# A fused two-block transformer kernel: sums by token tile at the end of the experts, an earlier evacuation of heads and a split low-rank product in the gated layer

**Trace summary.** The page is one execution under the profiler, slowest core; times in us unless marked ns, Lnnn a source line. Parts: engine busy times, 40 slices in busy tenths (PEclk is TensorE's granted clock), DMA queues, the critical chain, the costliest instruction groups (busy, mean ns, idle before and its releaser), DMA issues.

```text
span 1854.7 us, 30390 instructions
## 1 busy us (share of the span) xinstructions
PE 1799.0 (97%) x11077; PEld 1564.8 (84%) x11077; DVE 1248.9 (67%) x1702; ACT 1082.4 (58%) x1556; POOL 72.9 (4%) x74
## 2 busy tenths in 40 slices
PE   6999999999999989999999999999999999999998
PEld 3997788788878779799989899988789998989997
DVE  5677776899989967665567665556575556756554
ACT  6546666577778747654454554455564445765443
POOL 2000000100000000000000000010100001000000
PEclk8899999999999999999999999999999999999999
DMA  8655754399999943365555566644455555335552
GB/s 339 141 167 205 252 179 132 121 345 367 352 338 375 353 162 134 115 214 183 191 173 191 169 209 191 191 160 148 137 182 190 187 190 183 129 122 192 189 187 77
DMA packets 104328, 373.67 MB, mean 201 GB/s; under 512 B 12968, under 2 KB 13552, under 8 KB 104226
## 3 DMA queue, kind: packets, MB, share of 16 engines
q1 hardware_dynamic: 101010, 362.29, 57.0%
q0 software_dynamic: 3216, 9.97, 2.3%
HBM read 369.06 MB, written 3.15 MB: 201 GB/s over the span
## 4 chain that ended last, share of the span: by engine, by line
PE 88%; DVE 6%; ACT 3%; issue 1%; DMA 1%; POOL 0%; SPq 0%; DVEq 0%; POOLq 0%; ACTq 0%
PE work L1423 54%; PE acc L1423 33%; DVE s_wlo L777 2%; PE work L1432 2%; ACT s_whi L770 1%; DMA s_raw<-in_weights 1%; ACT s_xth L967 0%; POOL s_rs L827 0%; ACT s_arena L944 0%; DVE s_arena L2557 0%; DVE s_h L2303 0%; DVE s_xtl L2314 0%; ACT s_xf L1025 0%; POOL s_wlo L777 0%; ACT s_xf L1182 0%
## 5 line engine op out<-in xcount | busy, mean ns | idle before, releaser
L777 DVE TENSOR_TENSOR s_wlo<-s_raw,s_whi 128x1024 fp32r<-128x1024 f32 x673 | 809.9, 1226 | 404.4 <-ACT s_whi L770 402.5
L770 ACT CAST s_whi<-s_raw 128x1024 fp32r<-128x1024 f32 x684 | 702.1, 1049 | 451.4 <-PE work L1423 292.6
L1423 PE MATMUL work<-s_xth,s_whi 128*128 128x256 f32 x1664 | 476.4, 286 | 5.0 <-DVE s_wlo L777 4.4
L1423 PE MATMUL work<-s_xtl,s_whi 128*128 128x256 f32 x1664 | 472.2, 284 | 0.0
L1423 PE MATMUL work<-s_xth,s_wlo 128*128 128x256 f32 x1664 | 472.2, 284 | 0.0
L1423 PEld LDWEIGHTS work<-s_xth,s_whi 128*128 128x128 f32 x1664 | 320.5, 193 | 12.0 <-issue 10.0
L1423 PEld LDWEIGHTS work<-s_xtl,s_whi 128*128 128x128 f32 x1664 | 320.8, 193 | 1.3 <-issue 0.2
L1423 PEld LDWEIGHTS work<-s_xth,s_wlo 128*128 128x128 f32 x1664 | 320.6, 193 | 0.0
L1423 PE MATMUL acc<-s_whi,s_oth 128*128 128x512 f32 x768 | 301.4, 392 | 3.1 <-DVE s_otl L2260 3.1
L1423 PE MATMUL acc<-s_wlo,s_oth 128*128 128x512 f32 x768 | 299.8, 390 | 0.0
L1423 PE MATMUL acc<-s_whi,s_otl 128*128 128x512 f32 x768 | 299.5, 390 | 0.0
(11 more groups left out here) (332 smaller groups left out, 1651.4 us busy)
## 6 DMA issues: line engine op xcount, KB each, us to landing
s_raw<-in_weights SPq DMA_DIRECT2D x684, 512.0 KB, 4.3
s_gb<-in_brow POOLq DMA_DIRECT2D x12, 512.0 KB, 4.4
bias_rows<-s_arena POOLq DMA_DIRECT2D x1, 2048.0 KB, 46.7
s_h<-in_x SPq DMA_DIRECT2D x1, 1024.0 KB, 11.6
s_arena<-bias_rows POOLq DMA_DIRECT2D x2, 512.0 KB, 7.6
out<-s_h SPq DMA_DIRECT2D x2, 512.0 KB, 2.8
s_cst<-in_cst SPq DMA_DIRECT2D x1, 900.0 KB
s_arena<-bias_rows POOLq DMA_DIRECT2D x2, 256.0 KB, 5.2
```

What stands on the lines that cost most here:

```text
L770: act.copy(whi[:, k % SPL, :], raw[:, k % RAW, :]).then_inc(hi_made, 1)
L777: eng.tensor_tensor(wlo[:, k % SPL, :], raw[:, k % RAW, :], whi[:, k % SPL, :].bitcast(F32), ALU.subtract)\
L1423: return pe.matmul(o, lhs, rhs, start=start, stop=stop, **kw)
```

**Old kernel.**

| | before |
| --- | --- |
| time, median of 3 runs | 1865.22 us (1861.26 to 1868.18) |
| the profiled execution, its own time | 1856.4 us |
| its span | 1854.7 us |
| PE busy | 1799.0 us, 97% |
| VectorE busy | 1248.9 us, 67% |
| ScalarE busy | 1082.4 us, 58% |
| mean granted TensorE clock | 0.991 |
| chain that ended last | PE 88%, VectorE 6%, ScalarE 3% |

**Computes.**

```python
def hier_moe(h, w_rg, b_rg, w_re, b_re, w_e_gate, w_e_up, w_e_down):
    ...
    comb = (oh_g[:, :, None] * comb_e[:, None, :]).astype(t.dtype)
    y = jnp.zeros_like(t)
    for gi in range(N_GROUPS):
        a = jax.nn.silu(jnp.einsum('td,edf->tef', t, w_e_gate[gi])) * jnp.einsum('td,edf->tef', t, w_e_up[gi])
        y = y + jnp.einsum('tef,te,efd->td', a, comb[:, gi], w_e_down[gi])
    return y.reshape(B, S, D)

def first_block(...):
    ...
        x = x + g2 * hier_moe(...)
    return rms_norm(x, final_norm_w)

def gla_mixer(xn, w_in, w_gate_up, b_gate, head_norm, w_o):
    proj = xn @ w_in
    q, k, v, g, a_low = jnp.split(
        proj, np.cumsum([GLA_DK, GLA_DK, GLA_DV, GLA_DV]).tolist(), axis=-1)
    log_gate = jax.nn.log_sigmoid(
        (a_low @ w_gate_up + b_gate).astype(jnp.float32)) / GLA_GATE_NORMALIZER
    ...   # chunked recurrence, o for each head
    o = rms_norm_2(o, head_norm).reshape(b, s, GLA_DV).astype(xn.dtype)
    return (o * jax.nn.silu(g)) @ w_o
```

**Change tried.** Three places:

1. End of the experts. The sum of token tile 0 is closed by `last(0)` as soon as its own terms are in. The terms of tile 1 and `last(1)` come behind it, with one more product in front, over a zeroed block where no group overflowed, which formerly ran only on overflow. VectorE updates and norms tile 0 before it touches tile 1, ScalarE copies the transposed tile 0 (`x_hi_quad`) before the mean square of tile 1, the low parts of tile 0 are made before the norm of tile 1, and two weight tiles are split later.
2. Gated layer, heads. At ("gg", 1) ScalarE and VectorE split one weight tile fewer before they go on to the evacuation of the transposed heads.
3. Gated layer, low rank. The plain fp32 product of s_xf with a slice of s_smw becomes three products of parts of that slice (LOW) with the parts of the activations that are there already. The sum of the two parts into s_xf, 128x2048, is dropped.

```diff
+        LOW = [x[:, 0, 0:P].rearrange("p (a b) -> p a b", a=KC) for x in (OTh, OTl)]
...
-        gb_rows, gb_freed = [B_G1, B_G2, B_FINAL], [(h_ready, 4), (h_ready, 8), (h_ready, 12)]
+        gb_rows, gb_freed = [B_G1, B_G2, B_FINAL], [(h_ready, 4), (h_ready, 10), (h_ready, 12)]
...
 # scalar
+                elif s.name == "nblk" and a == ("gg", 1):
+                    split.upto(s.k + s.nk + SPL - 1)
...
                     if j == 2:
-                        for t in range(NT):
-                            for q in (2 * t, 2 * t + 1):
-                                x_hi_quad(j, q)
-                            act.wait_ge(h_ready, nh - 2 * (NT - 1 - t))
-                            mean_sq_h(t, 0)
+                        mean_sq_h(0, 0)
+                        for q in (2, 3):
+                            x_hi_quad(j, q)
+                        act.wait_ge(h_ready, nh)
+                        mean_sq_h(1, 0)
...
                 elif s.name == "res2":
                     nacc += 1
-                    for t in range(NT):
-                        h_wait()
-                        mean_sq_h(t, 4)
+                    h_wait()
+                    mean_sq_h(0, 4)
                     split.upto(s.k + 4)
-                    nh += 2 * NT
+                    for q in (0, 1):
+                        x_hi_quad(2, q)
+                    nh += 2
+                    h_wait()
+                    mean_sq_h(1, 4)
+                    nh += 2
...
 # tensor
                         pe.wait_ge(ov, 7 * NE + 2)
-                        for t in range(NT):
-                            for c in range(2):
-                                mm(ACC[:, 2 * t + c, :], SELT[:, NG, t * P:t * P + P],
-                                   YG[:, NG, 512 * c:512 * c + 512], False, False)
+                        for c in range(2):
+                            mm(ACC[:, c, :], SELT[:, NG, 0:P], YG[:, NG, 512 * c:512 * c + 512], False, False)
                 elif s.name == "spread":
                     ...
-                    pe.wait_ge(y_free, NG)
-                    for g in range(NG - 1):
-                        for c in range(2):
-                            mm(ACC[:, 2 + c, :], sel_r(g, 1), y_hi(g, c), g == 0, False)
-                            mm(ACC[:, 2 + c, :], sel_r(g, 1), y_lo(g, c), False, False)
                 elif s.name == "scatter":
-                    wait_units(selt)
-                    for t in range(NT):
+                    def last(t):
                         for c in range(2):
                             ins = mm(ACC[:, 2 * t + c, :], SELT[:, NG - 1, t * P:t * P + P],
                                      YG[:, NG - 1, 512 * c:512 * c + 512], False, True)
                         ins.then_inc(acc_full, 1)
+
+                    wait_units(selt)
+                    pe.wait_ge(y_free, NG)
+                    last(0)
+                    pe.wait_ge(y_zero, 1)
+                    for c in range(2):
+                        mm(ACC[:, 2 + c, :], SELT[:, NG, P:S], YG[:, NG, 512 * c:512 * c + 512], True, False)
+                    for g in range(NG - 1):
+                        for c in range(2):
+                            mm(ACC[:, 2 + c, :], sel_r(g, 1), y_hi(g, c), False, False)
+                            mm(ACC[:, 2 + c, :], sel_r(g, 1), y_lo(g, c), False, False)
+                    last(1)
...
                     for kc in range(KC):
-                        ins = mm(bank(u)[0:16, 0:S], SMW[:, kc, 44:60], XF[:, kc, :], kc == 0, kc == 7)
+                        ins = mm3(bank(u)[0:16, 0:S], [x[:, kc, :] for x in LOW], xs_(XT, kc), kc == 0, kc == 7)
...
 # vector
                         split.upto(s.k + s.nk + 2)
-                        tell_pe(dve.tensor_tensor(XF[:], XTh[:].bitcast(F32), XTl[:].bitcast(F32), ALU.add))
+                        link(dve.tensor_copy(LOW[0], SMW[:, :, 44:60]))
+                        sync()
+                        tell_pe(dve.tensor_tensor(LOW[1], SMW[:, :, 44:60], LOW[0].bitcast(F32), ALU.subtract))
...
+                elif s.name == "nblk" and a == ("gg", 1):
+                    split.upto(s.k + s.nk + SPL - 1)
...
                         if a == 2:
-                            for q in range(4):
+                            for q in (2, 3):
                                 x_lo_quad(a, q)
...
                     by_row(0, row)
                     update(0)
+                    frow = gb_row()
+                    split.upto(s.k + 3)
+                    final(0, ask(0, 4))
                     by_row(1, row)
-                    frow = gb_row()
+                    update(1)
+                    x_lo_quad(2, 0)
+                    second = ask(1, 4)
+                    x_lo_quad(2, 1)
                     link(dve.tensor_copy(IDB[:], IDENT))
                     link(dve.tensor_scalar(DROP[:], cst("strict"), 1.0, DROPPED, ALU.subtract, ALU.mult))
-                    first = ask(0, 4)
-                    update(1)
-                    final(0, first)
-                    final(1, ask(1, 4))
+                    final(1, second)
                     split.upto(s.k + 4)
...
                 elif s.name == "edown":
-                    split.upto(s.k + (4 if a == EXPERTS - 2 else 6))
+                    split.upto(s.k + (4 if a >= EXPERTS - 2 else 6))
```

More of the change, by code:

```diff
@@ L1405, in norm_tr @@
                 nonlocal nh
+                if norm == 2 and t == 1:
+                    nh += 2
                 for half in range(2):
@@ L1663, in _ @@
                 elif s.name in ("res1", "res2"):
-                    nh += 4
+                    nh += 4 if s.name == "res1" else 2
                 elif s.name == "scales":
```

**After the run.** The edit saved 0.71% of the run time.

| | before | after |
| --- | --- | --- |
| time, median | 1865.22 us (7 runs, 1860.62 to 1868.22) | 1849.67 us (7 runs, 1846.77 to 1857.38) |
| ratio, 95% interval | | 0.9929 (0.9905 to 0.9953) |
| the profiled execution, its own time | 1856.4 us | 1856.93 us |
| its span | 1854.7 us | 1855.0 us |
| its mean granted TensorE clock | 0.991 | 0.987 |

The change makes the kernel faster by 0.71%, 13.2 us by the ratio (8.8 to 17.7 us). The two profiled executions don't show it: they took the same time. That is the first thing to explain, and the granted clock (0.991 against 0.987) is the first hint.

A forecast was written before the change was run, and what follows sets the result against it. TensorE, 97% busy, was taken to bound the kernel; its idle and slow time at three places was to give 4.6 + 0.8 + 1.6 = 7.0 us, so 1858.2 us, range 1853.5 to 1863.5.

The forecast's parts named there:

- End of the experts: Behind the experts' sums: closing tile 0 first lets transposes start sooner; those of tile 1 come near 665 instead of 666.60, 1.6 us.
- the base: Whole kernel: the time before the change, from which the 7.0 us sum was subtracted to give 1858.2 us.
- Heads: Gated layer, output product: splitting one weight tile fewer removes about 3.0 us of wait and 1.6 us of slow records, together 4.6 us.
- Low rank: Gated layer, low-rank product: 3.63 us become 24 products of parts at 0.119 us, 2.9 us, saving 0.8 us.
- The sum that VectorE dropped: Gated layer, low rank: VectorE's dropped 2.28 us was already hidden.
- The zero product: End of the experts: the added product makes tile 1 close 1.8 us later, near 656.5.
- the time of the first transposes: End of the experts: with tile 0's norm under tile 1's sums, transposes start at about 656.5 instead of 659.34.
- about 1 us, perhaps twice: End of the experts: TensorE waits this long as VectorE updates tile 1 before tile 0's low parts and splits a weight tile last.
- The late weight tile: End of the experts: VectorE splits the fourth weight tile last, named among the reasons for TensorE waiting about 1 us, perhaps twice.
- the 0.7 us of the transposes: End of the experts: the low clock after the 4.61 us stop gives back 0.7 us at the transposes, 1.75 against 1.03.

The follow-up runs named there:

- run 35: Not a label but a count: the kernel before, unchanged, executed 35 times on one chip beside four other kernels; median 1863.56 us.

**Why the forecast came out above the time.**

The forecast was 1858.2 us, 7.0 us below the median before, with a range down to 1853.5; the median came to 1849.67 us, and the ratio of 0.9929 (0.9905 to 0.9953) stands for 13.2 us. The main cause of the measured gain is the end of two stops of TensorE: the stop ahead of the gated layer's output product with the low clock behind it, 5.0 us, and the stop behind the experts' sums, 3.0 us. With 0.85 us from the low-rank product this is 8.85 us, ratio 0.9953. The lengths of the changed stages show it, cut at instructions that all kernels share, in eight profiled executions: two each of the kernels before and after, one with each of the three parts alone, and one of the kernel before with both stops filled with idle products. They repeat to about a tenth of a microsecond, but for the end of the experts before the change, which took 38.9 to 39.0 us in three profiles and 39.7 in a fourth.

Two steps of the forecast failed. The term for the end of the experts, 1.6 us, was mis-sized: it measured 3.0 us. And the base, a median of three executions, with about 5 us to either side, was too narrow: with all terms right the sum would have given 1865.22 less 8.85, or 1856.4 us, and the median came out 6.7 us lower still. The two measurements of the whole change, 13.2 us (8.8 to 17.7) and 10.4 us (6.7 to 14.0) by their ratios, both hold it, the first at its very edge.

Point by point:

- **Heads, said to bring 4.6 us: right, measured 5.0 us.** The forecast was that the two evacuating engines wait for a weight tile that they need not split yet, and that the 3.14 us wait of TensorE and the slow records behind it go together. With this part alone the stage fell from 26.1 to 21.1 us and the kernel by 5.2 us (ratio 0.9972, 0.9953 to 0.9990). With the wait kept and filled with idle products it fell to 24.5 us at a granted clock of 1.00 instead of 0.93, so 1.6 us are the clock, which is what the forecast had read from the records' distance of 0.43 us against 0.23. The Trainium skill, page "TensorE: Matmul & The Clock Gate", Part 1, gives 426.7 ns from start to start for 512 columns at 1.2 GHz and 215.7 ns at 2.4 GHz; the traces have 0.427 us and 0.227 us, so the low level agrees and the high one is a little slower here.
- **Low rank, said to bring 0.8 us: right, 0.85 us** (4.10 us before and 3.25 us after, from the scales product to the next projection). The sum that VectorE dropped was hidden, as was said. The Trainium skill, page "FP8 and Floating Point Precision", TensorE Precision Notes, has fp32 in four passes; the eight fp32 products took 0.454 us each and a product of parts 0.12 us, 3.8 times less, which agrees.
- **End of the experts, said to bring 1.6 us: mis-sized, it brought 3.0 us.** The zero product, the order of the sums and the time of the first transposes were foreseen: these start 14.8 us behind the last expert's transposes instead of 17.7, 3.0 us earlier, where 2.8 were forecast. What failed is the step behind it: of this lead the forecast kept only 1.6 us up to the transposes of tile 1, because TensorE would wait for VectorE "about 1 us, perhaps twice". Measured, the transposes of tile 1 also came 3.0 us earlier (22.0 us behind the last expert's instead of 25.0). TensorE did wait, but 0.37 and 0.76 us, 1.13 in all, and the first of these for ScalarE. The late weight tile, ready at 671.2 us, held nothing: the next products that read a low weight part start at 672.4 us. And the stop that went away gave back the clock, eight transposes in 1.04 us instead of 1.75 and four products in 1.22 us instead of 2.04, which by the distances between starts is 1.2 us and pays for the waits. The forecast named only the 0.7 us of the transposes. Filling the stop with idle products, which brings the clock back but no earlier input, left the stage at 38.9 us instead of 39.0: the clock alone is worth little there, because VectorE's results then come last. The 3.0 us are the earlier input; no kernel had the earlier input at the low clock, so this split is worked out from the starts and not measured by itself.
- **The base and the range: wrong.** The forecast subtracted its sum from a median of three executions and allowed about 5 us to either side. The kernel before, run 35 times on one chip, took 1858.3 to 1860.4 us in 16 executions and 1863.3 to 1868.7 us in 19. The three known times, 1861.26 to 1868.18 us beside 1856.4 us for the profiled one, already spanned 12 us. Where an execution falls is mostly decided outside the changed code: up to the end of the experts the same instructions took 641.6 to 648.5 us over the eight profiles, and the gated layer up to the heads 72.6 to 75.6 us, the longer ones at a lower granted clock. That is nearly 10 us, more than the change is worth.
- **The profiles before and after, 1854.7 and 1855.0 us, look like no gain** for just this reason. The execution after lost 6.9 us in the first stage and, with the 0.85 us that the low rank saves there added back, 2.3 us in the gated layer; 8.85 less 9.2 is the 0.3 us that it ended later. A second profile of the changed kernel with a first stage of 641.8 us ended at 1848.8 us. The Trainium skill, page "TensorE: Matmul & The Clock Gate", Part 1, states for the matmuls at a kernel's start that the number of slow ones varies from run to run. Here it also varies far behind the start: the same instructions had 0.83 and 1.00 of full clock between 160 and 170 us, and 0.95 and 1.00 in the gated layer.

Open: whether the change brings more than 8.85 us by its effect on the clock elsewhere. The medians depend on which group of executions they caught. The quickest executions on record are 1856.4, 1856.7, 1856.9 and 1857.2 us for the kernel before and 1846.8, 1848.0, 1849.0 and 1849.6 us for the changed one, 8.4 us apart in the mean. When the whole change was measured again, on another chip than the parts for the heads and the experts, five of its six executions were in the lower group, and they are 8.4 us below the nine lower ones of 17 before. Over both measurements 4 of 13 executions with the change were in an upper group and 13 of 24 without it. The unchanged kernel's own share was 4 of 12 in one set and 19 of 35 in another, so chance is not excluded. The instructions of the first 640 us are the same in both kernels, so no way is known in which the change could act there. But in the first measurement the difference is above 8.85 us within the groups too (12.4 us for four executions against two, 10.3 us for three against five); these are few executions, and nothing here settles it.

**What to carry to other kernels.**

Cut the traces of both kernels at instructions that they share, and compare the stages: here two long unchanged stages agreed to 0.1 us while whole executions differed by 10 us, so a 3 us gain could be read that twelve timed runs could hardly tell from zero. Where executions fall into groups, compare like with like. Size the range of a forecast by the spread of the executions first, and by the doubt in the sum second. When a stop of TensorE goes away, look at the records behind it for what the clock gives back, and ask whether another engine's result comes last there: with the stop filled and no input earlier, the clock gave back 1.6 us at one stop and 0.1 us at the other.

**What was not expected of the hardware.**

The kernel before, run 35 times on one chip, fell into two groups 7 us apart (means 1859.6 and 1866.4 us), with a mean granted clock of 0.9886 and 0.9846. Apart from the stages at the stops only two stages varied over eight profiled executions: 641.6 to 648.5 us at the start and 72.6 to 75.6 us in the gated layer, while 578.8 us and 496.6 us of dense work repeated to a tenth.
